# Decay attention: where in a head the second eviction of a projection and the gate product stand

## What was changed

In the programs of both ScalarE and VectorE the second eviction of a head's own projections moves from query tile 4 to query tile 5 in heads 0 to 13 (heads 14 and 15 had it there). In VectorE's program the gate product of the finished pair moves from query tile 3 to query tile 1 of heads 2, 4, ..., 14. TensorE's program and all waits stay as they are.

```diff
 # act_program
-                        if qt in (2, 4 if h < FOX - 2 else 5) and mine:
+                        if qt in (2, 5) and mine:
                             project(*mine[qt // 4])
...
 # dve_program
-                        if qt in (2, 4 if h < FOX - 2 else 5) and mine:
+                        if qt in (2, 5) and mine:
                             project(*mine[qt // 4])
-                        if qt == 3 and h % 2 == 0 and h:
+                        if qt == 1 and h % 2 == 0 and h:
                             gate(h // 2 - 1)
```

## The computation

```python
def forgetting_attention(u, k, v, cum):
    q = u.reshape(B, S, FOX_HEADS, FOX_HEAD_DIM)
    ...
    def block(args):                       # 128 queries, all heads
        qi, ci, s0 = args
        logits = jnp.einsum('bqhd,bkhd->bhqk', qi, k) * scale
        logits = logits + (ci[..., :, None] - cum_k[:, :, None, :])
        logits = jnp.where(mask[None, None], logits, -jnp.inf)
        p = jax.nn.softmax(logits, axis=-1)
        return jnp.einsum('bhqk,bkhd->bqhd', p, v)

def mixer_sublayer(x, mem, w_in, w_mem_kv, w_out, main_fn):
    h = x @ w_in
    ...
    y = jnp.concatenate([y_main * jax.nn.silu(g_main), y_mem * jax.nn.silu(g_mem)], axis=-1)
    return y @ w_out
```

## Where the time went without the edit

| | before |
|---|---|
| time, median of 3 runs | 3129.71 us (3127.8 to 3132.06) |
| time of the profiled execution | 3128.82 us |
| its span | 3127.0 us |
| PE busy | 2965.6 us (95%) |
| PEld busy | 2453.0 us (78%) |
| DVE busy | 1510.9 us (48%) |
| ACT busy | 921.5 us (29%) |
| POOL busy | 1041.4 us (33%) |
| granted TensorE clock, mean | 0.986 of full speed |
| stretch of the heads with decay, about | 2291 to 2845 us |

### One profiled run, no edit

The page is one execution under the profiler, slowest core; times in us unless marked ns, Lnnn a source line. Parts: engine busy times, 40 slices in busy tenths (PEclk is TensorE's granted clock), DMA queues, the critical chain, the costliest instruction groups (busy, mean ns, idle before and its releaser), DMA issues.

```text
span 3127.0 us, 37139 instructions
## 1 busy us (share of the span) xinstructions
PE 2965.6 (95%) x14854; PEld 2453.0 (78%) x14854; DVE 1510.9 (48%) x2276; ACT 921.5 (29%) x1604; POOL 1041.4 (33%) x458
## 2 busy tenths in 40 slices
PE   7999989899999999999999999998999999999996
PEld 3886778888787888888888877786887787777785
DVE  5943138887525313131334353546246566654545
ACT  5122236664113101010111112303145455543302
POOL 1333240001585434344444442342321222112242
PEclk9999999999999999999999999998999999999998
DMA  5534573221532111111111111111331211111112
GB/s 237 201 120 163 182 233 85 72 71 62 181 115 101 48 50 52 48 47 47 47 53 47 61 54 54 34 48 29 108 121 55 57 52 55 55 48 48 34 48 88
DMA packets 118665, 258.94 MB, mean 83 GB/s; under 512 B 47292, under 2 KB 69340, under 8 KB 114288
## 3 DMA queue, kind: packets, MB, share of 16 engines
q1 hardware_dynamic: 118512, 256.81, 25.2%
HBM read 212.30 MB, written 45.97 MB: 83 GB/s over the span
## 4 chain that ended last, share of the span: by engine, by line
PE 73%; DVE 15%; ACT 5%; issue 3%; DMA 2%; POOL 1%; SPq 1%; ACTq 0%; DVEq 0%; POOLq 0%
PE ps L424 21%; PE ps L426 21%; PE ps L425 21%; ACT tmp L1758 3%; DVE tmp L2482 2%; PE ps L1655 2%; PE ps L1266 2%; DVE acc L2286 2%; DVE Ea L2259 2%; DVE tmp L2927 2%; PE ps L1641 1%; PE ps L1254 1%; DMA raw<-in_w 1%; DVE Z L2262 1%; DVE mx L2711 1%
## 5 line engine op out<-in xcount | busy, mean ns | idle before, releaser
L831 POOL TENSOR_TENSOR whi<-raw,onesf 128x1024 fp32r<-128x1024 f32 x191 | 370.4, 1939 | 1942.8 <-PE ps L426 1869.6
L424 PE MATMUL ps<-Hb_hi,whi 128*128 128x512 f32 x1424 | 573.9, 403 | 11.6 <-DVE Y L2684 5.9
L426 PE MATMUL ps<-Hb_hi,wlo 128*128 128x512 f32 x1424 | 556.7, 391 | 0.0
L425 PE MATMUL ps<-Hb_lo,whi 128*128 128x512 f32 x1424 | 556.1, 391 | 0.0
L833 POOL TENSOR_TENSOR wlo<-raw,whi 128x1024 fp32r<-128x1024 f32 x191 | 513.9, 2690 | 14.9
L424 PEld LDWEIGHTS ps<-Hb_hi,whi 128*128 128x128 f32 x1424 | 268.8, 189 | 62.6 <-issue 8.1
L426 PEld LDWEIGHTS ps<-Hb_hi,wlo 128*128 128x128 f32 x1424 | 267.9, 188 | 57.9
L425 PEld LDWEIGHTS ps<-Hb_lo,whi 128*128 128x128 f32 x1424 | 268.8, 189 | 48.2
L1758 ACT ACTIVATE tmp<-tmp,mx 128x1280 f32<-128x1280 f32 (+2 forms) x192 | 187.1, 975 | 105.9 <-DVE mx L2927 90.6
L1758 ACT ACTIVATE tmp<-ps 64x256 f32<-64x256 f32 (+2 forms) x97 | 57.8, 596 | 540.5 <-PE ps L426 467.3
L424 PE MATMUL ps<-Uhi,whi 128*128 128x512 f32 x512 | 199.2, 389 | 0.0
(11 more groups left out here) (455 smaller groups left out, 5817.5 us busy)
## 6 DMA issues: line engine op xcount, KB each, us to landing
raw<-in_w SPq DMA_DIRECT2D x201, 512.0 KB, 3.5
adas<-in_ada SPq DMA_DIRECT2D x16, 1024.0 KB, 4.8
raw<-in_w SPq DMA_DIRECT2D x44, 256.0 KB, 3.8
adaE<-in_ada SPq DMA_DIRECT2D x4, 2048.0 KB, 22.9
gate_d<-gst SPq DMA_DIRECT2D x16, 512.0 KB, 2.7
v_d<-VS SPq DMA_DIRECT2D x2, 4096.0 KB, 14.2
ncB<-cum_d SPq DMA_DIRECT2D x16, 512.0 KB, 3.6
Vx<-v_d SPq DMA_DIRECT2D x16, 512.0 KB, 4.3
```

The costliest lines, as they stand in the source:

```text
L424: nc.tensor.matmul(o, wh, xh, start=start, stop=False)
L425: nc.tensor.matmul(o, wh, xl, start=False, stop=False)
L426: return nc.tensor.matmul(o, wl, xh, start=False, stop=stop)
L831: nc.gpsimd.tensor_tensor(whi[b][:, 0:w], raw[b][:, 0:w], onesf[:, 0:1].to_broadcast([P, w]), ALU.mult).then_inc(S("split_hi"), 1)
```

## Expected

Query tiles 4 to 7 bound by VectorE's row minima and ScalarE's exponentials. Gate product 11.5 us, evictions 0, less 1 to 2 us in head 14: -10 us, so 3119.5 us, range 3114 to 3126 us.

## Timing with the edit

Change in run time: -0.42%.

| | before | after |
|---|---|---|
| time, median of 6 runs each | 3130.89 us (3127.8 to 3134.84) | 3117.7 us (3114.8 to 3122.0) |
| ratio, 95% interval | | 0.9958 (0.9948 to 0.9968) |
| time of the profiled execution | 3128.82 us | 3122.0 us |
| its span | 3127.0 us | 3120.2 us |
| granted TensorE clock, mean | 0.986 | 0.984 |

The time fell by 13.2 us. The profiled execution of after was the slowest of its six, and had lost 4.8 us by the rescaling after head 0 (2329.07 us, before 2324.26 us); 4.7 us of it were lost ahead of the first row minimum of head 0 (2296.03 against 2291.31 us), at parts of the kernel that the change doesn't touch. The heads are therefore compared one by one. The length of head `h` runs here from the rescaling of the output (L2262, 64x1024) after head `h - 1` to the one after head `h`.

A forecast was written before the change was run, and what follows sets the result against it.

The forecast's parts named there:

- The middle of a head is paced by VectorE and ScalarE: Query tiles 4 to 7: the chain runs through row minima and exponentials; the gate product lies on it in full, 1.90 us.
- It costs 1.64 us in a head: Rescaling to transposes of query tile 6: even head 25.84 us, odd 24.20 us; seven heads give 11.5 us.
- Five steps of fill work on TensorE hide it at tile 1: Query tile 1: product delays minima of tile 2 by some 1.3 us, behind five fill steps of 0.68 us; costs nothing.
- The eviction at tile 5 moves waits and gives about nothing: The 1.03 us wait at tile 5 goes, returns at tiles 6 and 7; counted as 0, a few us either way.
- 1 to 2 us of the gate's gain are lost in head 14: Head 14, whose fill differs: 1 to 2 us of the gate product's gain lost, making the sum -10 us.
- The slower end: Eviction at tile 5 delays tiles 6 and 7, 1 us in each of 14 heads; half the gate's gain lost; 3138 us.

## Afterwards

### Why the prediction was right

The prediction was -10 us; the kernel went from 3130.89 to 3117.7 us, 13.2 us less. The main cause is the gate product, VectorE's multiplication of a finished pair of heads by its gate: moved alone from query tile 3 to tile 1 it gave 11.8 us (3119.28 against 3131.07 us). Before, it stood on VectorE ahead of the row minima of query tile 4, where TensorE was about to run out of other work, and its whole length lay on the chain of waits. At tile 1 it costs nothing: with the product shrunk there to one of its 1,024 columns, the even heads stayed at 33.48 us. (A head goes through eight query tiles; in each TensorE makes the scores and later transposes their exponentials, which VectorE's row minima and ScalarE must have made first. The length of a head runs from one rescaling of its output, L2262, to the next. Heads 2, 4, ..., 14 have the gate product; "even heads" are 2 to 12.)

- *The middle of a head is paced by VectorE and ScalarE, and the gate product stands at the mouth of that stretch, on the chain in full.* Right. With the product shrunk to one column where it stood, 1.07 us of its length were gone, and the even heads fell by 1.05 us.
- *It costs 1.64 us in a head, by the even head's excess over the odd one.* Right in kind, a little small. Moved alone, it took the even heads from 35.23 to about 33.4 us, 1.8 us. The odd head, at 33.6 us, was not quite the same head without a gate: it kept waits of 0.18 us at the scores and 0.32 us at the transposes of tile 6, where the even head without the product had none and 0.16 us. Six heads give 10.9 us instead of 9.8. Why the even head has the shorter waits is open.
- *Five steps of fill work on TensorE hide it at tile 1.* Right: no wait of TensorE shows at tiles 2 to 4 in the even heads of the trace after.
- *The eviction at tile 5 moves waits and gives about nothing, within 0.2 us in a head.* Right. In odd heads the wait of 1.03 us at the transposes of tile 5 is gone, waits of 0.17 and 0.32 us at the scores and transposes of tile 6 became 1.15 us at the transposes of tile 6 and 0.37 us at the scores of tile 7, and the head went from 33.60 to 33.41 us. With the evictions moved alone the time did not change: 3130.92 against 3131.07 us.
- *1 to 2 us of the gate's gain are lost in head 14, whose fill differs.* A loss was there, but smaller, and the trace gives another reason. Up to the transposes of tile 6 that head gained 0.99 us (they start 24.30 instead of 25.29 us after its beginning), 0.65 us less than the 1.64 counted. In head 14 no GpSimd work ran beside the gate product, and it took 1.21 us there and not 1.92 us as in the six others: there was no stall to win back. With the product shrunk to one column in its old place there, 1.07 us shorter, that stretch of the head fell by 1.01 us, to 24.28 us. The whole length of the head fell by 1.96 us, from 35.55 to 33.59 us. The other 0.97 us came in the stretch from those transposes on, 10.26 us at a granted clock of 0.73 before and 9.29 us at 0.84 after (1 is the upper of the two levels, 2.4 GHz, and 0.5 the lower, 1.2 GHz). It can't be credited to the change: in the kernel where only GpSimd's split in heads 2 to 12 was held back, head 14 has its order of work from before, and that stretch took 9.32 us at 0.84.
- *The slower end, evictions that delay tiles 6 and 7 beyond what they gave back.* It did not occur in any head.

By the heads the sum is 6 x 1.8 for the gate product, 1.0 in head 14, 7 x 0.19 in the odd heads, and about -0.06 in each even head for the moved eviction: 10.8 + 1.0 + 1.3 - 0.4 = 12.7 us, against 13.2 us measured. The forecast had 9.8 for the six heads, close to nothing for head 14 and nothing for the evictions; each of the three was about 1 us too small, and that is why the forecast fell 3 us short.

What the prediction had not seen is what the 1.92 us were made of. It took them as the product's own length; 0.70 us of it was a stall behind GpSimd, for with GpSimd's split of a weight panel held back until the product was done, the product took 1.21 us. The sum for the six heads did not suffer, because the difference of two heads had the stall in it; that was luck in so far as the prediction never asked what the length consisted of.

### What to carry to other kernels

In this loop over tiles that grow, the same operation was free in an early tile (its length made no difference at tile 1) and cost its full length in a later one (at tile 3, 1.05 us for 1.07 us): find the first tile where the matrix engine waits for the other two, and put what only has to be done "some time" ahead of it. Take the price of an operation in place from two stretches that differ in it alone, not from its length elsewhere: here two heads gave 1.64 us and the move itself 1.8 us, for something that needs 1.21 us. Moving work from one late tile to the next moved the waits here and gave 0.1 to 0.2 us in a head of 33.6 or 35.2 us.

### What the runs showed of the hardware

A VectorE operation that reads two tensors from SBUF can stall behind a GpSimd operation, and the stall counts as busy time. The gate product took 1.92 us when it began 1.06 us into GpSimd's 1.90 us product, the first half of the split of a weight panel, and 1.21 to 1.22 us in every head once the two did not meet, in its new place or with GpSimd held back. In the kernel before it started at 2509.46 us; counted back from its end, its own 1.21 us began at 2510.17 us, 0.13 us before GpSimd's recorded end at 2510.30 us. A product of one column paid the same 0.71 us (0.85 instead of 0.14 us), so it is a wait and not shared bandwidth. It works the other way too: GpSimd's next operation took 3.23 us instead of 2.40 us while the whole product held it up, and 2.38 us when the product covered one column.

The Trainium skill says so on its page "SBUF — State Buffer", section "SBUF: two separate sides": VectorE and GpSimd share a pair of SBUF ports as an exclusive lock for the whole instruction, taken by VectorE operations in a 2-port mode, or with two SBUF inputs where the GpSimd operation reads SBUF, and whoever comes second blocks fully. The traces agree, with 1.92 against 1.21 us and 3.23 against 2.40 us.

A sign that tells such a stall in a profile: the same line, shape and type with two lengths (min 1207, median 1918 ns before). Curing it in place helped little: with the GpSimd work held until the product was done, the cast at the end of the eviction, a copy within SBUF, met it next (0.79 to 0.81 instead of 0.42 us in all six heads), and half of the 0.70 us was gone again. That kernel took 3131.06 against 3130.82 us, no gain, where moving the product away from both the stall and the chain gave 11.8 us.
